# Issuing the down-projection weights of the routed experts as their buffers come free

**Trace summary.** One profiled execution on the slowest core, in us unless ns is written; L12 is line 12 of the kernel. 1 busy time (PEld: TensorE's weight loads), 2 busy tenths in 40 slices (PEclk: granted clock), 3 DMA queues, 4 the chain that ended last, 5 costly groups with the idle time before them and its releaser, 6 DMA issues. The chain is left out here.

```text
span 2029.0 us, 20342 instructions
## 1 busy us (share of the span) xinstructions
PE 1544.4 (76%) x7609; PEld 791.7 (39%) x7609; DVE 562.2 (28%) x1126; ACT 317.1 (16%) x620; POOL 195.8 (10%) x196
## 2 busy tenths in 40 slices
PE   3797888795976878877338979987958768788663
PEld 1685563542322323322116856645423323233221
DVE  0534435621110111101615253355201111111116
ACT  0322450110000000000012234411100000010000
POOL 0000000141010110110000000002401101111000
PEclk7898799697987988989768987996979888899887
DMA  7534418179999999996475344182799999999964
GB/s 291 189 108 165 170 22 322 69 252 424 411 408 417 408 403 390 401 424 239 186 278 160 125 148 163 42 325 77 283 423 405 416 406 397 415 398 397 403 243 173
DMA packets 114674, 576.90 MB, mean 284 GB/s; under 512 B 41644, under 2 KB 44220, under 8 KB 73480
## 3 DMA queue, kind: packets, MB, share of 16 engines
q1 hardware_dynamic: 93992, 534.35, 66.3%
q0 software_dynamic: 20512, 41.09, 5.4%
q10 hardware_dynamic: 64, 0.07, 0.0%
HBM read 565.09 MB, written 40.39 MB: 298 GB/s over the span
## 5 line engine op out<-in xcount | busy, mean ns | idle before, releaser
L993 PE MATMUL bank<-ring,arena_a 128*32 128x512 f32 (+2 forms) x2432 | 518.3, 691 | 218.0 <-DMA ring<-in_w_expert_gu 213.8
L993 PEld LDWEIGHTS bank<-ring,arena_a 128*32 128x32 f32 (+2 forms) x2432 | 175.4, 145 | 528.1 <-issue 527.1
L1017 PE MATMUL bank<-arena_b,arena_a 128*32 128x512 f32 (+2 forms) x800 | 207.4, 601 | 12.6 <-DMA arena_b<-in_w_expert_down 11.5
L1497 DVE SCALAR_TENSOR_TENSOR arena_a<-arena_a,slot_w,bank 128x256 f32<-128x256 f32 x64 | 30.8, 480 | 658.1 <-ACT arena_a L1737 631.8
L1737 ACT ACTIVATE arena_a<-bank 128x256 f32<-128x256 f32 x64 | 24.7, 385 | 915.5 <-PE bank L993 896.7
L1793 POOL DMA_INDIRECT scratch_y<-arena_a,slot_idx x64 | 63.6, 994 | 917.1 <-DVE arena_a L1514 915.9
L778 PE MATMUL bank<-win_hi,xmT_hi 128*128 128x512 f32 (+1 forms) x288 | 110.8, 385 | 26.0 <-DVE arena_a L1141 23.4
L1017 PE MATMUL bank<-arena_a 128*32 128x512 f32 (+2 forms) x416 | 116.0, 595 | 0.0
L1513 DVE COPY arena_a<-bank 128x512 f32<-128x512 f32 x64 | 44.3, 692 | 249.0 <-PE bank L1017 249.0
L779 PE MATMUL bank<-win_hi,xmT_lo 128*128 128x512 f32 (+1 forms) x288 | 111.2, 386 | 0.0
L780 PE MATMUL bank<-w_lo,xmT_hi 128*128 128x512 f32 (+1 forms) x288 | 110.7, 384 | 0.0
(11 more groups left out here) (266 smaller groups left out, 1667.2 us busy)
## 6 DMA issues: line engine op xcount, KB each, us to landing
ring<-in_w_expert_gu SPq DMA_DIRECT2D x128, 2048.0 KB
arena_b<-in_w_expert_down SPq DMA_DIRECT2D x88, 1024.0 KB, 22.3
ring<-in_w_mod SPq DMA_DIRECT2D x24, 2048.0 KB
arena_a<-in_w_expert_down SPq DMA_DIRECT2D x40, 1024.0 KB
ring<-in_w_in SPq DMA_DIRECT2D x10, 2048.0 KB
ring<-in_w_out SPq DMA_DIRECT2D x4, 2048.0 KB
ring<-scratch_y SPq DMA_DIRECT2D x4, 2048.0 KB, 10.8
ring<-scratch_y SPq DMA_DIRECT2D x8, 1024.0 KB, 17.1
```

The source lines that it names most:

```text
L993: ins = pe.matmul(psum[b % 2][r:r + w, :], xT[:, k, r:r + w], ring_view(gu_slot(n))[:, k, :], start=(k == 0), stop=(k == KD - 1))
L1017: ins = pe.matmul(psum[5 + f][r:r + w, :], hT[b % 2][:, k, r:r + w], down[n % ND][:, k, CH * f:CH * f + CH], start=(k == 0), stop=(k == 1))
```

**Old kernel.**

| | before |
|---|---|
| time, median of 3 runs (lowest to highest) | 2042.72 us (2030.75 to 2043.41) |
| time of the profiled execution | 2030.75 us |
| its span in the profile | 2029.0 us |
| TensorE matmul busy | 1544.4 us (76%) |
| VectorE busy | 562.2 us (28%) |
| ScalarE busy | 317.1 us (16%) |
| SyncE's queue of DMA transfers | 534.35 MB, 66.3% of 16 engines |
| DMA of the core over the span | 576.90 MB, mean 284 GB/s |

**Task.**

```python
def expert_block(args):
    tok, e = args
    gu = x[tok] @ w_gu[e]                                            # 1024 x 512, 2 MB per expert
    return (jax.nn.silu(gu[:, :D_EXPERT]) * gu[:, D_EXPERT:]) @ w_down[e]   # 256 x 1024, 1 MB per expert

out = lax.map(expert_block, (buf_tok.reshape(n_blocks, MOE_BLOCK), blk_e))
routed = jnp.zeros_like(x).at[buf_tok].add(out.reshape(n_slots, dm) * buf_w[:, None].astype(x.dtype))
sgu = x @ w_sgu
shared = (jax.nn.silu(sgu[:, :D_SHARED]) * sgu[:, D_SHARED:]) @ w_sdown
```

**Modification.** The issue order of the loads inside SyncE's loop over blocks is changed. Before, iteration b issued the down weights of block b itself, and then the gate/up weights whose buffers block b leaves. After, it issues the gate/up weights first, and then the down weights of every load n whose buffer was last used by block b-1 (load n-6), after a wait for the down product of block b-1. In iteration 0 the wait for `entries_ready` comes after the first gate/up load instead of ahead of it. The bytes loaded, the buffers and all other engines' programs are the same.

```diff
                 for b in range(NB):
-                    if b == 0:
-                        sp.wait_ge(entries_ready, 1)
-                        for n in range(PRE, ND):
-                            load_down(n, loaded(n))
-                    for n in block_loads(b):
-                        if n >= ND:
-                            sp.wait_ge(y_full, BLOCK_OF[n - ND] + 1)
-                            load_down(n, loaded(n))
                     gu_now = [n for n in range(NG, E) if BLOCK_OF[n - NG] == b]
+                    down_now = [n for n in range(PRE, E) if (BLOCK_OF[n - ND] + 1 if n >= ND else 0) == b]
                     if gu_now:
                         sp.wait_ge(gu_full, b + 1)
                     for n in gu_now:
                         load_gu(n, loaded(n))
+                    if b and down_now:
+                        sp.wait_ge(y_full, b)
+                    if b == 0:
+                        sp.wait_ge(entries_ready, 1)
+                    for n in down_now:
+                        load_down(n, loaded(n))
                     if b == SHARED_LOAD:
                         sp.wait_ge(residual_ready, TILES)
```

**Estimate beforehand.** The prediction took the DMA engines to bound most of the expert loop. 5 us at the loop's start and 11.5 us of waits at its end made 16.5 us off 2042.7, or 2026 us, range 2008 to 2045.

**Effect.** New time over old: 1.0058, so slower.

| | before | after |
|---|---|---|
| median, runs | 2039.05 us, 11 | 2051.21 us, 11 |
| lowest to highest | 2030.75 to 2043.86 us | 2039.76 to 2064.88 us |
| profiled execution | 2030.75 us | 2062.63 us |

The ratio after to before is 1.0058 with a 95% interval from 1.0034 to 1.0083: the change makes the kernel slower by about 12 us. The profiled execution of after is one of its slowest, so its span is used here to see where time goes, and the medians to say how much.

The account below looks back on a forecast made before the run.

Parts of the forecast that it names:

- The engines bound the loop: Expert loop: DMA share 1.00 at 413 GB/s; no byte moves away, so gains only from idle engines or arrival order.
- About 2 MB a layer move into idle time at the loop's start: Loop start: three down loads instead of one go out before the queue fills; 2.5 us a layer, 5 us in all.
- The lead of 1.7 down loads: Full stretch of the loop: down loads run on average 1.7 ahead of the old order, using up most of the early lead.
- the down loads pass the norm's loads: Loop end: three down loads were issued behind the norm's loads; with the new order TensorE's 11.5 us wait goes.
- The strongest way to a slower kernel: After small blocks, three more down loads ahead of a gate/up load: 2.5 us in each of eight places, 2063 us.
- the class within 1%: Whole kernel: time within 1% of before, chance 0.62, against 0.30 for faster and 0.08 for slower by over 1%.
- The rival: SyncE's queue: the new wait for the down product delays issues; old pace would stay at 2046 to 2055 us; no chance given.

**Why the prediction was wrong.**

The prediction was 2026 us (2008 to 2045), a gain of 16.5; measured were 2051.21 us, a loss of 12 against the 2039.05 us of the kernel before.

The main cause of the loss is the place of the down loads in SyncE's queue around three blocks of each layer (11, 18 and 25, each behind a block of one and a block of two experts). The change issues three down loads ahead of the gate/up load that such a block waits for, and leaves one behind it, where three had been. The block starts later, and during its product of 9 us, whose end is what lets the next gate/up loads be issued, the DMA engines run out of work for 4 to 6 us. When two of the three loads were held back behind the gate/up loads in these six places, and nothing else was altered, the changed kernel went from 2051.21 to 2026.95 us. The other way round, a kernel with the changed loop but each block's down loads at the old pace (behind the gate/up loads of the iteration before, which is the old order of the queue but for the loop's two ends) took 2019.36 us, and with two of three down loads put ahead in these six places 2051.03 us. Both pairs of kernels move loads from one side of the awaited load to the other, so what the later start and what the shortage behind it cost by themselves is not told apart.

Point by point:

- The engines bound the loop, so the change can gain only where they idle or where the order of arrival holds TensorE up. That held, but it was read one way only. A share of 1.00 over 100 us was taken as something that any order would keep. It was kept by the old order: a change of order can also make idle time, for which the prediction's sum has no term, and it made 17.0 and 16.3 us of it in the loops of the two layers. This is the step that failed.
- About 2 MB a layer move into idle time at the loop's start, worth 5 us in all. This failed in sign. With the changed kernel's start alone (down loads 6 to 12 early), and the old pace elsewhere, the kernel took 8.1 us more (2027.43 against 2019.36). The sum did not give 5 us either: two loads early, less the 1.7 that the lead was to use up, leave 0.3 of a load of 2.5 us, 0.8 us a layer and not 2.5. The early down loads slow the small transfers that write the routing table and gather block 4's rows: TensorE's wait for those rows in the second layer went from 2.2 to 9.2 us, and the DMA share of the ten microseconds behind it fell to 0.19. The idle time was the time of a chain of small dependent transfers and was not free to fill. The Trainium skill, in "DMA: Bandwidth & Descriptors", section "Issuing engines are not separate DMA queues", says that DMAs started by different engines run on the same 16 DMA engines and interleave. The trace agrees as far as it goes: beside the early loads it took 8.1 us instead of 4.2 us from the gather's issue to TensorE's use of its rows.
- The lead of 1.7 down loads through the middle of the loop was given no cost of its own. Outside the three places that held: the changed kernel with two of three loads held back there, which keeps the early start and the lead elsewhere, took 2026.95 us, and the old pace with the early start alone 2027.43 us. In the three places the lead was the loss.
- At the loop's end the down loads pass the norm's loads, and TensorE's wait for them, 11.5 us in two places, goes. The mechanism was right, and the term was too small: with the norm's loads put back ahead, the kernel at the old pace went from 2019.36 to 2037.09 us, 17.7 us. It was enough that one down load a layer passed them; the last two stood behind them in both. The wait was only part of it. Before the change the down product right behind it ran for 5.38 us in the first layer and 5.37 in the second, with the granted clock at 0.90 over 940 to 960 us after TensorE's idle time; in the changed kernel it took 3.60 us, and the clock over 940 to 960 us was 1.00. In the kernel with the norm's loads put back, the waits (10.6 us) and the slower products (6.22 and 5.37 us where 3.60 would do) make 15.0 us of the 17.7; where the rest goes is not shown.
- The strongest way to a slower kernel named the right place, three more down loads ahead of a gate/up load after the small blocks, and priced it at 2.5 us in each of eight places. By the order of the blocks there are six, three a layer, and each cost 4.0 us (24.3 / 6) in the changed kernel and 5.3 us (31.7 / 6) at the old pace. A slower kernel by over 1% was given 0.08. What would have shown the danger is the sum at one block: the product takes 8.7 us, and behind the load that it waits for stand one gate/up load and one down load, at 413 GB/s 7.6 us of work, where there had been 12.7. In the trace it was less still, 3.0 and 9.2 us, as most of that gate/up load was through when the product began.

The measured 0.6% falls in the class within 1%, which had been given 0.62, but that is luck: a loss of 24.3 us that the sum left out and one of 8.1 us with the wrong sign stand against a gain of 17.7 us. These steps lead from one kernel to the next: from 2037.09 us with the norm's loads ahead of the last down loads, 17.7 us off for putting them behind the first of these, 8.1 on for the early start, 0.5 off for the lead elsewhere, and 24.3 on for the three places, to 2051.21 us. So they sum to the difference of the ends, 14.1 us, by their nature, and are no check of each other. What is a check is that the first of these kernels takes the time of the kernel before (2037.91 us, timed beside it). That 12.2 us are measured between before and after is because the kernel before took 2039.05 us when it was timed with the changed one.

The rival, that SyncE's wait for the down product delays its issues, fell. That wait is in the changed kernel and in every kernel made from it, and with the down loads at the old pace behind it the kernel took 2019.36 us; with the norm's loads put back as well it took the 2037 us of the kernel before, which has no such wait. It holds a down load back to about 4.5 us behind its gate/up loads (issued at 701.88 and 706.34 us in the changed kernel), and it never delays a gate/up load, because the gate/up product that the next one waits for comes later on TensorE than the down product in question.

**What to carry to other kernels.**

In a queue that refills a ring, look at the load that the consumer waits for and at what stands behind it: in this kernel this had to last as long as the work whose end lets the next load out, or the engines idled in a loop whose time they set. Early was not free even for data that is certain to be needed: loads that filled the queue first pushed back those that were needed first, and beside a chain of small dependent transfers they lengthened the chain. What paid was to leave the down loads where they were and to move the loads that nothing waits for soon (here the norm's operands) behind one that something does: 2019.36 us, 18 us under the kernel before.

**What the runs showed of the hardware.**

With the bytes, the buffers and all engines' work the same, the order in one queue moved the time from 2019.36 to 2051.21 us, 1.6%. A kernel with loads still to issue can leave the engines idle: while SyncE waited, their share went from 0.98 over 717 to 722 us to 0.08 over 727 to 732 us. The Trainium skill, in "DMA: Bandwidth & Descriptors", section "Anatomy of one DMA — SWDGE (gpsimd) path", states it as "DMA engines do not wait on semaphores": the issuing sequencer does, and the engines only consume their queues. The trace agrees, with 0.08 over 727 to 732 us while the next gate/up load was not issued until 733.50.

Unexpected was how much a bulk stream lengthened small transfers here. With two 1 MB loads more issued beside them, GpSimd waited 4.3 us longer for the last of 18 indirect writes (5.78 against 1.44 us), and a gather of 128 rows 3.9 us longer to be usable (8.1 against 4.2).
